# Recurrence scan: the chunk inverse turned by 64x64 identity products in the half product's banks, with one eviction for both

### What is the reference?

```python
def rwkv7_scan(r, w, k, v, kk, b, s0):
    def step(s, inp):
        r_t, w_t, k_t, v_t, kk_t, b_t = inp
        sa = jnp.einsum('bhvk,bhk->bhv', s, kk_t)
        s = s * w_t[:, :, None, :] - sa[..., None] * b_t[:, :, None, :] + v_t[..., None] * k_t[:, :, None, :]
        return s, jnp.einsum('bhvk,bhk->bhv', s, r_t)
    s, ys = lax.scan(step, s0, xs)
```

### What does the change do?

The two 128x128 transposes of a half become eight 64x64 products, each of one corner of X with a 64x64 identity. They are written to columns 256 to 383 of banks 2s and 2s+1, which hold the half product in columns 0 to 127, so bank 4 is not used any more. One ACT operation of 512 elements a partition, in four pieces of 128, replaces two of 256, and both operands of the step lie in one tile XP; one semaphore between TensorE and ACT replaces two in each direction. The tile's order is (direction, which, block, token), and the masked write of level 5 and the solve follow that order.

```diff
@@ -1280,10 +1280,10 @@
     KR0 = [scan_take(512).rearrange("p (d j t) -> p d j t", d=2, j=4) for _ in range(2)]
     SC1 = [[scan_take(512).rearrange("p (j a t) -> p j a t", j=4, a=2) for _ in range(2)] for _ in range(2)]
     SC0 = [scan_take(512).rearrange("p (d j t) -> p d j t", d=2, j=4) for _ in range(2)]
-    XT = [scan_take(512).rearrange("p (j d t) -> p j d t", j=4, d=2) for _ in range(2)]
+    XP = [[t[:, 512 * s:512 * s + 512].rearrange("p (d k j t) -> p d k j t", d=2, k=2, j=2) for s in range(2)]
+          for t in (ring[3], scan_take(1024))]
     X = scan_take(512).rearrange("p (j h t) -> p j h t", j=4, h=2)
     NT = scan_take(512).rearrange("p (h j t) -> p h j t", h=2, j=4)
-    PS = scan_take(512).rearrange("p (s d j t) -> p s d j t", s=2, d=2, j=2)
     RS = scan_take(512).rearrange("p (d j t) -> p d j t", d=2, j=4)
     PM = scan_take(512).rearrange("p (d j t) -> p d j t", d=2, j=4)
     ST = [scan_take(256).rearrange("p (j t) -> p j t", j=4) for _ in range(2)]
@@ -1293,7 +1293,6 @@
     prepared, exps_ready = signal("chunk_prepared"), signal("decays_ready")
     grams_ready, x_filled = signal("grams_ready"), signal("inverse_filled")
     x_ready, nt_ready, xt_last = signal("inverse_ready"), signal("couplings_ready"), signal("turned_inverse_last")
-    turned, xt_ready = signal("inverse_turned"), signal("turned_inverse_ready")
     p_done, p_ready, dx_done = signal("half_product_done"), signal("half_product_ready"), signal("step_done")
     scores_done, scores_read, tok_done = signal("scores_done"), signal("scores_read"), signal("tokens_done")
     tok_read = signal("tokens_read")
@@ -1372,13 +1371,9 @@
                                        (kdT, bT)[which][d][h, j, chunk_at(d, i)], ident64[h], start=True, stop=True)
             ins.then_inc(tok_done.sem, 1)
 
-        def turn(s, first=False):
-            pe.wait_ge(x_ready)
-            if not first:
-                pe.wait_ge(xt_ready)
-            for j in (2 * s, 2 * s + 1):
-                ins = M.transpose(psum[4][:, P * j:P * j + P], X[:, j, :, :].rearrange("p h t -> p (h t)"), ident)
-            ins.then_inc(turned.sem, 1)
+        def turn(s):
+            quads(lambda j, d, h: psum[2 * s + d][HALF[h], 2 * P + 64 * (j % 2):2 * P + 64 * (j % 2) + 64],
+                  lambda j, d, h: X[HALF[d], j, h, :], lambda j, d, h: ident64[HALF[d]], s)
 
         def half_product(s):
             quads(lambda j, d, h: psum[2 * s + d][HALF[h], 64 * (j % 2):64 * (j % 2) + 64],
@@ -1386,12 +1381,12 @@
 
         def step(i, s, lv):
             pe.wait_ge(p_ready)
-            half = lambda j, d, h: PS[HALF[h], s, d, j % 2, :]
-            xt = lambda j, d, h: XT[i % 2][HALF[h], j, d, :]
+            half = lambda j, d, h: XP[i % 2][s][HALF[h], d, 0, j % 2, :]
+            xt = lambda j, d, h: XP[i % 2][s][HALF[h], d, 1, j % 2, :]
             if lv < 5:
                 ins = quads(lambda j, d, h: psum[2 * s + h][HALF[d], P + 64 * (j % 2):P + 64 * (j % 2) + 64], xt, half, s)
             else:
-                ins = quads(lambda j, d, h: psum[2 * s][HALF[h], 256 + P * (j % 2) + 64 * d:320 + P * (j % 2) + 64 * d],
+                ins = quads(lambda j, d, h: psum[2 * s][HALF[h], 256 + P * d + 64 * (j % 2):320 + P * d + 64 * (j % 2)],
                             half, xt, s)
             ins.then_inc(dx_done.sem, 1)
 
@@ -1413,7 +1408,7 @@
             pe.wait_ge(sa_ready if d else rhs_ready)
             for j in range(4):
                 for h in HALF:
-                    ins = M.matmul(psum[5][h, 256 * d + 64 * j:256 * d + 64 * j + 64], XT[i % 2][h, j, d, :],
+                    ins = M.matmul(psum[5][h, 256 * d + 64 * j:256 * d + 64 * j + 64], XP[i % 2][j // 2][h, d, 1, j % 2, :],
                                    RS[h, d, j, :], start=True, stop=True)
             ins.then_inc(sa_done.sem, 1)
 
@@ -1444,9 +1439,10 @@
             ins.then_inc(out_done.sem, 1)
 
         def forward(i, s, lv):
-            turn(s, first=i == 0 and lv == 1 and s == 0)
+            pe.wait_ge(x_ready)
             if lv == 1:
                 pe.wait_ge(nt_ready)
+            turn(s)
             half_product(s)
 
         for i in range(NCH):
@@ -1507,15 +1502,11 @@
                 S.activation(EM[d][:, :, 1 - d:65 - d], g, ACT.Exp, scale=-RDECAY)
                 S.activation(PM[:, d], g, ACT.Exp, scale=RDECAY).then_inc(exps_ready.sem, 1)
 
-        def keep_turned(i, s):
-            act.wait_ge(turned)
-            S.activation(XT[i % 2][:, 2 * s:2 * s + 2], psum[4][:, 256 * s:256 * s + 256]
-                         .rearrange("p (j d t) -> p j d t", j=2, d=2), ACT.Identity).then_inc(xt_ready.sem, 1)
-
-        def keep_half(s):
+        def keep_half_and_turned(i, s):
             act.wait_ge(p_done)
-            S.activation(PS[:, s].rearrange("p d j t -> p d (j t)"), pair(s, 0, P), ACT.Identity)\
-                .then_inc(p_ready.sem, 1)
+            S.activation(XP[i % 2][s].rearrange("p d k j t -> p (d k) (j t)"),
+                         banks[:, 1024 * s:1024 * s + 1024].rearrange("p (q c) -> p q c", c=256)[:, :, 0:P],
+                         ACT.Identity).then_inc(p_ready.sem, 1)
 
         def keep_five(done, ready, d):
             act.wait_ge(done)
@@ -1536,8 +1527,7 @@
                     keep_five(rhs_done, rhs_ready, d)
             for lv in range(1, 6):
                 for s in range(2):
-                    keep_turned(i, s)
-                    keep_half(s)
+                    keep_half_and_turned(i, s)
                     if i and lv == 2 - s:
                         keep_five(sa_done, sa_ready, 1 - s)
                 if lv == 2 and i + 1 < NCH:
@@ -1603,9 +1593,9 @@
 
         def last_update(i, s):
             dve.wait_ge(dx_done)
-            V.copy_predicated(XT[i % 2][:, 2 * s:2 * s + 2].rearrange("p j d t -> p j (d t)"),
-                              last_mask.unsqueeze(1).to_broadcast([P, 2, P]),
-                              psum[2 * s][:, 256:512].rearrange("p (j c) -> p j c", j=2)).then_inc(xt_last.sem, 1)
+            V.copy_predicated(XP[i % 2][s][:, :, 1],
+                              last_mask.rearrange("p (d t) -> p d t", d=2).unsqueeze(2).to_broadcast([P, 2, 2, RC]),
+                              psum[2 * s][:, 256:512].rearrange("p (d j t) -> p d j t", d=2, j=2)).then_inc(xt_last.sem, 1)
 
         def first_update(s):
             dve.wait_ge(x_filled)
```

### What does the profiler show before the change?

One profiled execution on the slowest core, in us unless ns is written; L12 is line 12 of the kernel. 1 busy time (PEld: TensorE's weight loads), 2 busy tenths in 40 slices (PEclk: granted clock), 3 DMA queues, 4 the chain that ended last, 5 costly groups with the idle time before them and its releaser, 6 DMA issues. The chain is left out here.

```text
span 3208.3 us, 67261 instructions
## 1 busy us (share of the span) xinstructions
PE 2978.0 (93%) x29242; PEld 2453.6 (76%) x29242; DVE 1894.7 (59%) x3111; ACT 1158.9 (36%) x2206; POOL 361.0 (11%) x264
## 2 busy tenths in 40 slices
PE   6999799979999999999979999989988999988998
PEld 3778488868888887787767787878777787877777
DVE  3134655567555552284477988357767655776854
ACT  4111444433211131134554433226354424545342
POOL 1322000003343400153001000010000000000000
PEclk9999899989999999999999999989999999998999
DMA  8661000011212121212001332322101232210222
GB/s 315 260 230 53 2 4 4 4 74 47 63 62 65 59 66 60 66 58 66 1 1 57 101 98 85 103 82 79 60 4 41 83 95 68 73 41 4 73 86 79
DMA packets 62753, 230.18 MB, mean 72 GB/s; under 512 B 7456, under 2 KB 7968, under 8 KB 62240
## 3 DMA queue, kind: packets, MB, share of 16 engines
q1 hardware_dynamic: 62496, 226.36, 21.5%
HBM read 224.24 MB, written 2.10 MB: 71 GB/s over the span
## 5 line engine op out<-in xcount | busy, mean ns | idle before, releaser
L2769 DVE SCALAR_TENSOR_TENSOR x_all<-arena,vec,x_all 128x512 f32<-128x512 f32 x240 | 180.0, 750 | 10.4 <-ACT arena L2891 3.3
L372 PE MATMUL bank<-h_high_ffn,w_high_ffn 128*128 128x256 f32 (+1 forms) x656 | 169.3, 340 | 7.0 <-ACT arena L1989 7.0
L372 PE MATMUL bank<-h_low,w_high_ffn 128*128 128x256 f32 (+1 forms) x656 | 168.8, 338 | 0.0
L372 PE MATMUL bank<-h_high_ffn,ring_low 128*128 128x256 f32 (+1 forms) x656 | 167.4, 336 | 0.0
L2039 DVE SCALAR_TENSOR_TENSOR bank<-arena,vec,bank 128x512 f32<-128x512 f32 (+1 forms) x220 | 150.2, 701 | 25.5 <-DVE bank L2037 0.3
L2156 DVE SCALAR_TENSOR_TENSOR arena<-arena,vec 128x512 f32<-128x512 f32 x176 | 132.3, 752 | 19.5 <-ACT arena L2116 14.0
L2103 DVE TENSOR_TENSOR ring_low<-ring,w_high_b 128x1024 fp32r<-128x1024 f32 x72 | 87.9, 1223 | 92.8 <-ACT w_high_b L2098 92.4
L372 PE MATMUL bank<-h_high_b,w_high_b 128*128 128x512 f32 x320 | 131.1, 410 | 10.3 <-DVE h_low L3535 5.2
L372 PE MATMUL bank<-h_high_d,w_high_d 128*128 128x512 f32 x336 | 136.2, 405 | 4.3 <-ACT arena L2896 4.3
L372 PEld LDWEIGHTS bank<-h_high_ffn,w_high_ffn 128*128 128x128 f32 x656 | 123.4, 188 | 20.6 <-issue 7.3
L372 PEld LDWEIGHTS bank<-h_low,w_high_ffn 128*128 128x128 f32 x656 | 125.3, 191 | 13.7
(11 more groups left out here) (631 smaller groups left out, 7931.5 us busy)
## 6 DMA issues: line engine op xcount, KB each, us to landing
arena<-in_ada_w_dram SPq DMA_DIRECT2D x96, 512.0 KB, 6.1
ring<-in_ffn_up_dram SPq DMA_DIRECT2D x88, 512.0 KB, 3.6
ring<-in_d_branch_dram SPq DMA_DIRECT2D x56, 512.0 KB, 3.6
ring<-in_ffn_down_dram SPq DMA_DIRECT2D x48, 512.0 KB, 3.5
ring<-in_d_in_dram SPq DMA_DIRECT2D x32, 512.0 KB, 3.6
ring<-in_ab_in_dram SPq DMA_DIRECT2D x19, 512.0 KB, 7.1
ring<-in_c_in_dram SPq DMA_DIRECT2D x17, 512.0 KB, 3.6
ring<-in_d_join_dram SPq DMA_DIRECT2D x16, 512.0 KB, 3.5
```

Of the source, the lines that this page charges most:

```text
L372: ins = M.matmul(bank_of(tile % 2 if pair is None else pair, seg), w[:, at], x(k, seg), start=first, stop=last)
L2769: ins = V.scalar_tensor_tensor(y, halves2(cpad[i][:, tap:tap + LAT]), w, y, ALU.mult, ALU.add)
```

### How long did it take before?

| | us |
|---|---|
| median of 3 runs | 3206.92 (3205.69 to 3207.56) |
| span of the profiled execution, first to last instruction | 3208.3 |
| stretch from 372 to 680 us, which holds the scan | 308.0 |
| there: PE busy | 290.66 |
| there: weight loads (PEld) busy | 256.22 |
| there: DVE busy | 152.37 |
| there: ACT busy | 142.40 |
| granted clock of TensorE there | 0.98 |

### Did it help?

Change in run time: +1.0%.

The change made the kernel slower: 3243.11 us (median of 4 runs) against 3207.24 us, a ratio of 1.0105 with a 95% interval of 1.0093 to 1.0117. The forecast was 3178 us.

The account below looks back on a forecast made before the run. The prediction took TensorE's instruction stream as the bound: 120 turns times 0.29 us give 35 us, minus 6 us hidden behind VectorE, leaving about 29 us off 3207.24 us. Forecast 3178 us, range 3170 to 3192 us.

Parts of the forecast that it names:

- TensorE as the bound of the scan: From 372 to 680 us TensorE is busy 290.66 of 308 us, so the length of its instruction stream counts.
- a round (turn, half product and step, from one filler to the next): On TensorE, 0.98 us before; three times 0.23, or 0.69 us, after: 0.29 us less.
- The 6 us that the forecast took off for such rounds: About 24 turns follow the short solve and wait for VectorE's update anyway, hiding part of their gain: 6 us off.
- the product, 120 turns times 0.29 or 35 us: Gain on TensorE over all turns: 120 turns, each round 0.29 us shorter, give 35 us.
- the eight products' 0.23 us: Time of a step's eight products (483.04 to 483.27), taken also for the half product and the eight identity products.
- 19.9 us of idle time ahead of the half products: "Issue" time on TensorE ahead of the half products, 0.17 us a turn, counted among what goes.
- The longer eviction of 0.60 us: ACT's joint eviction of 512 elements, about 0.605 us, comes later but should not stall TensorE by much.
- The way named for a slower result: Identity products at half rate, 0.46 us, leave 7 us gain; eviction delays steps 24 us: about 3224 us; slower 0.04.

### Why was the prediction wrong?

The kernel took 3243.11 us, 36 us more than before, where 29 us less were forecast. The main cause: TensorE ran out of code. The change makes a turn of 32 instructions out of 4, since a float32 product of 64x64 is two weight loads and two matmuls, while a transpose is one of each. A chunk of the scan grew from 1646 to 1919 instructions of TensorE. They come in blocks of 16 KB, 256 instructions, and in the changed kernel a block took 3.61 us on the average and hardly ever under 3.3 us, so the chunk went from 24.49 to 27.07 us. Ten chunks make 25.8 us of the 36 us lost. In these ten chunks TensorE stopped at 64 of 75 block borders, and at 3 of 64 before; from 395 to 666 us its matmuls stood still for 31.7 us with no semaphore to wait for ("issue"), and for 0.2 us before.

That it is the number of instructions was tried by itself: with the identity products made in bfloat16 (a coarser X), 16 instructions a turn, the kernel took 3219.6 us; with each of them made twice, to the same values, 32 a turn, 3249.3 us, where the kernel before took 3213.8. The products' own time does not explain this. Those of the second kernel held TensorE for 53.6 us in the scan, only 8.9 us more than those of the first, while the kernel took 29.7 us more. And they held it for 13.8 us less than the float32 products of the changed kernel, yet it lost as much against the kernel before, 35.5 us and 35.9 us. What it shares with the changed kernel is the 32 instructions a turn.

- The forecast began with TensorE as the bound of the scan. That was right in name only. Before, it was busy for 290.66 of 308 us and stood still for code hardly anywhere, but its stream moved at 256 instructions per 3.80 us, while the stream of the bfloat16 kernel, which stops at 56 of 69 borders, moved at 3.69. The kernel before was within 3 to 5% of what the code supply gave (3.69 and 3.61). The busy share did not show this second limit; the count of instructions over the time did.
- The forecast priced a round (turn, half product and step, from one filler to the next) at 0.69 us instead of 0.98. For a round by itself that was right: the trace of the changed kernel has it, 468.02 to 468.71, where no block border falls in. Over the rounds between an output and the new state (10 of them without a border in the ten chunks), from weight load to weight load, the median is 0.75 us against 1.03 before, 0.28 less where 0.29 was forecast. Three rounds a chunk lie beside the solve, and their turn waits for VectorE: without a border they took 1.01 to 1.07 us, against 1.03 to 1.20 before. The 6 us that the forecast took off for such rounds come out of these numbers too, by an estimate (11 chunks, some 0.6 us of the gain lost in each).
- The step that failed is the product, 120 turns times 0.29 or 35 us. It took the eight products' 0.23 us, read from one step between slower stretches, for a rate that TensorE can hold. The forecast had no term for the code. At that rate 32 instructions pass in 0.23 us, 256 in 1.84 us, twice as fast as blocks arrive. Before, a round was 68 instructions in 0.98 us and a filler 64 in about 0.95 us, both some 3.7 to 3.8 us per 256, about what the supply gives. After, a round is 96 instructions; at 3.61 us per 256 these take 1.35 us, not 0.69, and the fillers leave nothing over to make up for it.
- The forecast counted among the gain 19.9 us of idle time ahead of the half products. That was idle time of the weight loads, while the array still ran the transposes: the matmuls of the same products have 0.0 us of idle time ahead of them in that stretch. That idle time did go, but the weight loads then waited for code instead: 41.9 us for "issue" from 395 to 666 us, against 18.6 before.
- The longer eviction of 0.60 us was rightly put down as free: with the joint eviction alone and the transposes kept, the kernel took 3215.9 us against 3214.2, a ratio of 1.0003 (0.9994 to 1.0013).
- The way named for a slower result, products at half rate and an eviction that holds up the step, 3224 us, did not happen. A slower result was given a chance of 0.04.
- Of the 36 us, some 27 lie between the first and the last product of the scan (292.0 us before, 319.4 after). The profiled execution of the changed kernel is another 4 us late at the scan's start, in code that the change leaves alone; profiled executions of other kernels with the same code there began the scan 0.9 to 5.7 us later than before too, so this is put down to the run. The rest lies behind the scan and was not followed up.

The Trainium skill, "Runtime: NRT & Kernel Launch", section "Instruction fetch mechanics", says that code is refilled in blocks of 16 KiB, 256 instructions; the trace agrees, with 128 matmuls and 128 loads from stop to stop and packets of 16 KB. It also says that crossing such a border is "mostly hidden"; here it was hidden before the change, with a stop at 3 of 64 borders, and not after, with stops at 64 of 75 that held matmuls up for as long as 1.1 us.

### What carries over to other kernels?

Where an engine runs many short instructions, count them in the stretch and divide by the time: a stream nearly as dense as one that already stops has little room for more, whatever the busy share says. Replacing one wide operation by several small ones that run side by side in less time is a trade of time for code, and each float32 product was four instructions here. Idle time "issue" that ends at every 256th instruction, in the midst of work without waits and in parts that the change did not touch, is the sign of it.

### What did the hardware show that was not expected?

- The packet of code itself took about 0.96 us, but from one stop to the next it was never less than 3.30 us. At the 64 stops of the ten chunks (medians) work began again 1.41 us after a packet had landed, and the next packet began 1.12 us after that; one such case is the fetch from 489.40 to 490.33, after the stop that ended at 488.30, with work again at 491.76. Before the change the packets landed 2.19 us ahead of their borders. So the supply looks limited by the delay of one block after another, and not by the bytes, which were 5 GB/s.
- The first chunk, in which the parts of a chunk before it are missing, became faster, 21.42 us (373.73 to 395.15) against 22.77 (369.62 to 392.39). Its 1155 instructions pass at 256 in 4.75 us, slower than code came. The POOL copies that open the chunks, in the timeline before and then after:

```profile
369.62 0.74 POOL L1664 COPY x_all<-gen 128x256 f32<-128x256 f32 x2 [98.34 <-DVEq L298]
392.39 0.53 POOL L1664 COPY x_all<-gen 128x256 f32<-128x256 f32 x1 [22.03 <-PE bank L1324]
```

```profile
373.73 0.74 POOL L1654 COPY x_all<-gen 128x256 f32<-128x256 f32 x2 [100.85 <-DVEq L298]
395.15 0.45 POOL L1654 COPY x_all<-gen 128x256 f32<-128x256 f32 x1 [20.68 <-PE bank L1323]
...
421.65 0.40 POOL L1654 COPY x_all<-gen 128x256 f32<-128x256 f32 x1 [24.60 <-PE bank L1323]
```

The second chunk, with 1866 instructions, already takes 26.50 us, where it took 23.72 before (392.39 to 416.11).

- A stationary of 64x128 among those of 64x64 was dear: after four such float32 products the next one came 0.59 us after the first (the median of 100 turns), after eight of 64x64 0.23 us.
